# Second half of an output projection done tile by tile, with its split weights resident and the turnings between the tiles

### Which function is being tuned?

```python
h = rmsnorm(x, mix_norm_w)
q, k, v, gu, gv, gate_a, gate_b = split(h @ w_in)
y_a = sliding_window_gqa(q, k, v, rel_bias, sinks) @ w_branch_attn
y_b = chunked_spatial_gating(gelu(gu), gelu(gv), ...) @ w_branch_gmlp
merged = sigmoid(gate_a) * y_a + sigmoid(gate_b) * y_b
x = x + merged @ w_out                              # the change acts here
# peer_ffn, over x2 = rmsnorm(x, ffn_norm_w):
qh = (x2 @ w_q).reshape(S, 8, 256)                  # 8 heads
s1, s2 = qh[..., :128] @ keys_1.T, qh[..., 128:] @ keys_2.T
idx, top_s = top-16 of the sums of the two top-16s  # of 16384 experts
gate = softmax(top_s)
act = gelu(einsum('thkd,td->thk', u_tab[idx], x2)) * gate
x = x + einsum('thk,thkd->td', act, v_tab[idx])
out = rmsnorm(x, final_norm_w)
```

### Which lines change?

The chunks of the right half get split buffers of their own, four high and four low, laid over memory that is free once the branch products are done (so ScalarE waits for `product_done` there, not for a released buffer). The left half stays as it was. The right half is done per token tile: all eight k blocks of tile 0, then of tile 1, and so on, with the turning of tile t - 1 behind the products of tile t. VectorE norms tile t - 1 behind its addition for tile t. The load of the final norm's weights, which lie in the same memory, is moved behind the stores of x2.

```diff
@@ -241,6 +241,8 @@
     m.w_high = at("w_high", [P, SPLITS, CHUNK], ring + 8 * slot, F32R)
     m.w_low = at("w_low", [P, SPLITS, CHUNK], ring + 9 * slot, F32R)
     m.stage = at("stage", [P, STAGES, CHUNK], ring + 10 * slot)
+    m.wo_high = at("wo_high", [P, STAGES, CHUNK], ring, F32R)
+    m.wo_low = at("wo_low", [P, STAGES, CHUNK], ring + 2 * slot, F32R)
     m.x = at("x", [P, GT, D], ring + 12 * slot)
     m.guv = at("guv", [P, GT * D], ring + 14 * slot)
     m.x2 = m.guv.rearrange("p (t d) -> p t d", t=GT)
@@ -432,6 +434,7 @@
         pt_masked = sem("pt_masked")
         pv_done = sem("pv_done")
         sg_done = sem("sg_done")
+        resident_from = (OUT_ROUND * SLOTS - (SLOTS - QKV_CHUNKS)) + STAGES
         branch_in = sem("branch_in")
         merged_ready = sem("merged_ready")
         rms2_ready = sem("rms2_ready")
@@ -622,13 +625,13 @@
 
                         sp.wait_ge(hn_ready, GT)
                         sp.dma_start(par[:, C_MIXW:C_MIXW + D], exp_params[:, E_FFNW:E_FFNW + D]).then_inc(ffnw_in, 16)
-                sp.dma_start(mem.finw, exp_params[:, E_FINW:E_FINW + D]).then_inc(finw_in, 16)
                 for t in range(GT):
                     sp.wait_ge(dve_taken, x2_taken(g, t))
                     sp.dma_start(x2_out[g * GT + t], x2[:, t, :]).then_inc(x2_stored, 16)
                 load_wq(2)
                 sp.wait_ge(x2_stored, 16 * GT)
                 sp.dma_start(xt, x2_out[0]).then_inc(xt_in, 16)
+                sp.dma_start(mem.finw, exp_params[:, E_FINW:E_FINW + D]).then_inc(finw_in, 16)
                 store_scores(0)
                 load_wq(3)
                 store_scores(1)
@@ -775,6 +778,11 @@
                         n = chunk_number(r, s)
 
                         pool.wait_ge(high_ready, g * CHUNKS + (n + 1))
+                        if n >= resident_from:
+                            c = n - resident_from
+                            pool.tensor_tensor(mem.wo_low[:, c, :], stage[:, s % STAGES, :],
+                                               mem.wo_high[:, c, :].bitcast(F32), ALU.subtract).then_inc(split_ready, 1)
+                            continue
                         pool.tensor_tensor(w_low[:, n % SPLITS, :], stage[:, s % STAGES, :],
                                            w_high[:, n % SPLITS, :].bitcast(F32), ALU.subtract).then_inc(split_ready, 1)
 
@@ -1019,7 +1027,7 @@
                     used.append(m)
 
                 pe.wait_ge(merged_ready, g * KO + KO)
-                for half in range(2):
+                for half in range(1):
                     for c in range(STAGES):
                         w = chunk_in(OUT_ROUND, half * STAGES + c, "p (k m) -> p k m", k=2)
                         for t in range(GT):
@@ -1035,11 +1043,21 @@
                             if c == STAGES - 1:
                                 last.then_inc(product_done, 1)
                         used.append(n)
+                for t in range(GT):
+                    n = N_OUT + GT + t
+                    bank_free(n)
+                    pe.wait_ge(split_ready, resident_from + STAGES + STAGES)
+                    for k in range(KO):
+                        tok = [a[:, k, t * P:(t + 1) * P] for a in (merged_high, merged_low)]
+                        w = [a[:, k // 2, k % 2 * GROUP:(k % 2 + 1) * GROUP] for a in (mem.wo_high, mem.wo_low)]
+                        first, last = three(bank[:, n % BANKS, :], tok, w, k == 0, k == KO - 1)
+                    last.then_inc(product_done, 1)
+                    if t > 0:
+                        turn_h2(t - 1)
 
             for g in range(EARLY):
                 group(g, g == FINAL)
-            for t in range(GT):
-                turn_h2(t)
+            turn_h2(GT - 1)
             for head in range(LEAD):
                 ask(2 * head)
                 ask(2 * head + 1)
@@ -1226,6 +1244,10 @@
                     return
                 r, s = divmod(n if n < QKV_CHUNKS else n + SLOTS - QKV_CHUNKS, SLOTS)
                 act.wait_ge(stage_loaded[s % STAGES], stage_loads(g, r, s) * 16 + 16)
+                if n >= resident_from:
+                    act.wait_ge(product_done, g * N_ALL + N_OUT)
+                    act.activation(mem.wo_high[:, n - resident_from, :], stage[:, s % STAGES, :], ACT.Copy).then_inc(high_ready, 1)
+                    return
                 act.wait_ge(split_free, g * CHUNKS + (n + 1))
                 act.activation(w_high[:, n % SPLITS, :], stage[:, s % STAGES, :], ACT.Copy).then_inc(high_ready, 1)
 
@@ -1642,9 +1664,11 @@
                             dve.wait_ge(residual_in[t], 16 * (g + 1))
                         dve.wait_ge(product_done, g * N_ALL + (n + 1))
                         dve.tensor_tensor(x2[:, t, cols], x2[:, t, cols], bank[:, n % BANKS, :], ALU.add).then_inc(dve_taken, 1)
-                dve.wait_ge(ffnw_in, 16)
-                for t in range(GT):
-                    norm_x2(g, t)
+                        if half == 1 and t == 1:
+                            dve.wait_ge(ffnw_in, 16)
+                        if half == 1 and t > 0:
+                            norm_x2(g, t - 1)
+                norm_x2(g, GT - 1)
                 dve.wait_ge(iota_in, 16)
                 for head in range(LEAD):
                     best_of_sets(head)
```

### What did one profiled run look like?

How to read it: one execution, slowest core, us unless ns; L and a number is a source line. 1 busy time by engine, 2 the same in 40 slices (tenths; PEclk the granted TensorE clock), 3 DMA queues, 4 the chain that set the end, 5 groups by cost and what they waited for, 6 DMA issues and landing times.

```text
span 3170.4 us, 24416 instructions
## 1 busy us (share of the span) xinstructions
PE 2819.7 (89%) x7566; PEld 1349.9 (43%) x7566; DVE 2294.7 (72%) x5642; ACT 588.1 (19%) x1126; POOL 1335.6 (42%) x1074
## 2 busy tenths in 40 slices
PE   8999899989999999989999999988777777777777
PEld 6777544434444444434344444433233322332322
DVE  1455376787688888887777777778777777777775
ACT  3321211131123232111112121111111111111110
POOL 2334144343344344443434444444444444444442
PEclk9999899999999999999999999999999999999999
DMA  4214499999999999999999999999999999999996
GB/s 149 80 61 148 166 421 415 410 419 400 397 379 419 420 405 414 419 419 400 418 386 407 415 413 416 410 407 421 422 421 421 422 421 422 411 416 413 421 416 284
DMA packets 187011, 1182.76 MB, mean 373 GB/s; under 512 B 20088, under 2 KB 29568, under 8 KB 53632
## 3 DMA queue, kind: packets, MB, share of 16 engines
q0 software_dynamic: 147456, 1073.81, 82.1%
q1 hardware_dynamic: 39424, 107.39, 9.2%
HBM read 1164.33 MB, written 16.79 MB: 373 GB/s over the span
## 4 chain that ended last, share of the span: by engine, by line
PE 55%; DMA 23%; DVE 14%; issue 5%; POOL 3%; ACT 1%; SPq 0%; DVEq 0%; ACTq 0%; POOLq 0%
PE banks L1176 30%; DMA row<-in_experts,index 22%; PE banks L846 7%; PE banks L1078 5%; DVE row L1784 4%; POOL row L797 3%; PE banks L903 2%; PE banks L904 2%; PE banks L905 2%; PE banks L1090 2%; PE banks L1100 2%; DVE diag L1666 1%; PE banks L1073 1%; PE banks L859 1%; DMA late_gates<-late_gates 1%
## 5 line engine op out<-in xcount | busy, mean ns | idle before, releaser
L1176 PE MATMUL banks<-row,diag 128*128 128x512 f32 x4096 | 1889.6, 614 | 314.8 <-DVE diag L1666 314.8
L797 POOL DMA_INDIRECT row<-in_experts,index x1024 | 1223.4, 1195 | 1591.2 <-PE banks L1176 1464.8
L1784 DVE CUSTOM_DVE_ANT_0 row<-row,hcur 128x1024 f32<-128x1024 f32 x1024 | 1231.9, 1223 | 513.2 <-DMA row<-in_experts,index 487.1
L1176 PEld LDWEIGHTS banks<-row,diag 128*128 128x128 f32 x4096 | 776.9, 195 | 1386.8 <-issue 867.5
L1403 ACT ACTIVATE gelu<-dots 128x2 f32<-128x2 f32 x512 | 104.1, 203 | 2033.8 <-DVE dots L1784 2033.4
L1666 DVE TENSOR_SCALAR diag<-params,gelu,gate 128x128 f32<-128x128 f32 x1024 | 307.1, 343 | 3.5 <-ACT gelu L1403 3.2
L846 PE MATMUL banks<-h2T,wq 128*128 128x512 f32 x512 | 225.2, 598 | 1.1 <-ACT h2T L1237 1.1
L778 POOL TENSOR_TENSOR w_low<-stage,w_high 128x1024 fp32r<-128x1024 f32 x46 | 112.0, 2437 | 209.4 <-ACT w_high L1230 209.4
L1078 PE MATMUL banks<-late_hT,late_stage 128*128 128x512 f32 x400 | 175.8, 592 | 0.3 <-ACT late_hT L1378 0.3
L846 PEld LDWEIGHTS banks<-h2T,wq 128*128 128x128 f32 x512 | 98.2, 192 | 124.7 <-issue 123.2
L1403 ACT ACT_TABLE_LOAD x101 | 129.6, 1283 | 1.8
(11 more groups left out here) (242 smaller groups left out, 1909.0 us busy)
## 6 DMA issues: line engine op xcount, KB each, us to landing
stage<-in_weights SPq DMA_DIRECT2D x38, 512.0 KB, 3.5
late_stage<-in_weights SPq DMA_DIRECT2D x38, 512.0 KB, 7.9
wq<-in_w_query SPq DMA_DIRECT2D x16, 1024.0 KB, 8.3
row<-in_experts,index POOLq DMA_INDIRECT x1024, 16.4
stage<-in_w_out SPq DMA_DIRECT2D x8, 512.0 KB, 3.8
xt<-merged_branches SPq DMA_DIRECT2D x8, 512.0 KB, 10.6
late_x<-in_x SPq DMA_DIRECT2D x8, 512.0 KB, 31.4
out<-xt SPq DMA_DIRECT2D x8, 512.0 KB, 8.0
```

The source lines that it names most:

```text
L797: pool.indirect_dma_start(out=rows[s], out_offset=None, in_=experts_in, in_offset=bass.IndirectOffsetOnAxis(ap=mem.index[:, i % INDEXES, k ...
L1176: last = pe.matmul(y[i // PH % 2][:, c, :], mem.diag[:, n % DIAGS, :], rows[SLOT_OF[n]][:, D + c * GROUP:D + (c + 1) * GROUP], start=False ...
L1784: last = dve.tensor_tensor_reduce(out=u, in0=u, in1=hcur[:, t % 2, :], scale=1.0, scalar=0.0, op0=ALU.mult, op1=ALU.add, accum_out=mem.dot ...
```

### How fast was the old version?

| | before |
|---|---|
| median of 3 runs | 3176.24 us (3173.7 to 3178.99) |
| profiled execution | 3172.16 us, span 3170.4 us |
| mean granted TensorE clock | 0.978 of full speed |
| TensorE matmul busy | 2819.7 us (89%) |
| VectorE busy | 2294.7 us (72%) |
| GpSimd busy | 1335.6 us (42%) |
| ScalarE busy | 588.1 us (19%) |
| chain that ended last | PE 55%, DMA 23%, DVE 14%, issue 5%, POOL 3% |

### What was predicted before the run?

The prediction took a serial chain from projection products through turnings and copies to first queries as the bound. Tail -5.9, turnings and standstills +8.0, split +2.8 us sum to +4.9 us: 3181 us, range 3176 to 3187.

### What happened to the run time?

New time over old: 1.0017, so close to no change.

The change made the kernel a little slower: 3180.74 us median (3175.98 to 3186.88, 20 runs) against 3174.76 us (3170.19 to 3181.16, 20 runs), ratio 1.0017 with a 95% interval of 1.0011 to 1.0023, so 3.5 to 7.3 us. The profiled execution took 3178.26 us against 3172.16 us before.

What follows compares the result with a forecast made beforehand.

Steps and rivals of the forecast that it cites:

- The chain: Projection products, four turnings with ScalarE copies, first queries: claimed serial on TensorE, a shift reaching the end nearly one for one.
- The standstills: Right half, before each turning moved between tiles: TensorE waits 2.1 us for VectorE's late norm, 4.2 us together.
- The split: Start of the right half's tile 0: four GpSimd splits in a row end at 309.8, TensorE ready at 307.0, +2.8 us.
- The saved tail: From last product to first query: only two turnings stay behind, 8.2 us instead of 14.1, saving 5.9 us.
- 1.9 us for each turning moved between the tiles: Right half of the projection: two turnings moved between tiles still cost TensorE their time, 2 x 1.9 us.
- The strongest way to the other side: Same section: norms overlap better and splits come in time, leaving saved tail and moved turnings, -2.1 us, 3174 us.

### Why the prediction came out right, and which of its terms did not

**The main cause.** The change costs 6.0 us by the medians because TensorE stands still for norms that VectorE makes too late. VectorE norms tile t - 1 behind its addition for tile t, so TensorE, which wants to turn tile t - 1 right after the products of tile t, waited 2.17 and 2.27 us between the tiles, and tile 3 behind the second wait took 7.37 us where tile 2 took 5.77, at a mean clock of 0.77. With the norm put right behind its own addition and nothing else altered, the section from the first product to the first query fell from 64.19 to 56.11 us (57.97 before the change) and the kernel took 3173.1 us, level with the kernel before (3174.02 us in that comparison). Putting this one ordering right takes the whole loss away. It is not the only cost: a wait of 2.5 us for the last split and two turnings between the tiles stay, and the shorter tail pays for them.

**The chain was read rightly, as far as it can be resolved.** The forecast held that the section is serial and that the end follows it one for one. Over five changed kernels sections from -2.2 to +6.2 us went with times from -4.2 to +6.0 us, in the same order, and apart by 2.0 us at most, within the 2.9 us that the intervals of the times allow. That the two profiled spans differ by 6.1 us, as the sections do (6.22 us), is partly chance: with both edits made (early norm, and one split given to VectorE) the section was 2.2 us shorter than before and the profiled span 0.7 us longer.

**The standstills.** Forecast 2.1 us each, 4.2 together; measured 4.4 as idle time. With the norm put right behind its own addition both were gone.

**The split.** Forecast 2.8 us of waiting, since GpSimd needs 2.4 us for each of four splits in a row; the trace shows 2.51 us. With one of the four given to VectorE the wait fell to 1.29 us.

**The saved tail.** Forecast -5.9 us; measured 14.08 - 7.66, so -6.4 us. The first of the two remaining turnings took 1.24 us and not 1.98.

**The step that was mis-sized: 1.9 us for each turning moved between the tiles.** It was taken from the tail before, where the turnings took 1.97 us at a mean clock of 0.59. Between the tiles, at the full clock (1.07 and 1.09 us for the eight), the transposes hold the next product back by 0.85 and 0.82 us, 1.7 us together and not 3.8. That made the sum 2.1 us too high. The three breaks in the row of products cost 0.8 us together beyond the waits and turnings; no term stood for that.

**The step that was missing: TensorE's clock.** No term stood for it. Tile 3 ran partly at 1.2 GHz behind the second standstill, which cost 1.6 us (7.37 against 5.77 us of tile 2). The two kernels with the standstills show it (the change; and the change with the fourth split made by VectorE, whose clock was 0.77 from 331.0 to 338.2 us), and the four without them do not: before, with the early norm, with both edits and with all turnings behind the last product the tiles ran at 1.00. So the standstills are the likely cause, by six traces; what else it takes is open, since tile 2 behind the first standstill of 2.17 us ran at 1.00. The Trainium skill, page "TensorE: Matmul & The Clock Gate", section on the HAM clock gate, says that the throttled state is the default and that activity releases it. The trace agrees in so far as tile 3, kept busy, came back to the full clock before its end: its products start 0.43 us apart up to 336.67 and 0.23 us apart behind. A further 1.6 us came from the first chunk of the left half, at a clock of 0.74 where the trace of before has 1.00. Nothing of the change runs ahead of it. With the same 2.69 us of idle time before it, that chunk ran wholly at the full clock in two of the six traces (before, and the fourth split on VectorE) and partly at 1.2 GHz in the other four. So this part can't be put down to the change by these traces; how often each kernel has it was not measured.

So misses cancelled. From the forecast 4.9 us go 2.1 us for the turnings, 0.5 us for the tail and 0.3 us for the split, and 1.6 us for tile 3, 0.8 us for the breaks and 0.2 us for the standstills come on top, which makes 4.6 us. The first chunk's 1.6 us, perhaps not of the change at all, bring it to the 6.2 us of the section. That the forecast of +4.9 us lies within the measured 3.5 to 7.3 us is in part luck.

**What the change could bring.** The strongest way to the other side was forecast as norms that overlap and splits in time, -2.1 us. With the norm right behind its addition and the fourth split made by VectorE the section came to -2.2 us and the kernel to 3169.78 us, ratio 0.9989 (0.9980 to 0.9998). That the two figures agree is chance: in the -2.2 us are 1.6 us of low clock in the first chunk and 1.3 us of a wait for the split that was left, and the turnings cost less than forecast. The turnings between the tiles do gain something once the norm is early: with the order by tiles and all four turnings left behind the last product the section took 59.34 us, with two of them between the tiles and the norm early 56.11 us. The place of the norm in VectorE's program had taken that gain away.

### What carries over to other kernels?

When work of one engine is moved between pieces of another's, check the producer's program order too: here the addition and the norm, placed behind the tile instead of beside it, stood as 2.2 us of idle time on TensorE in each of two rounds, although VectorE had been idle for 4.75 us just before. Take the price of a piece of TensorE work from rows at the clock that it will have in its new place; a turning took 1.97 us in a tail with gaps and held up the next product by under 0.9 us between full tiles. Where operands are made resident to change a loop's order, the consumer now needs the last of them before the first product, so the makers' whole queue counts (four splits in a row, 9.42 us), not the time of one.

### What did the runs show of the hardware?

The same eight transposes took 1.03 to 1.09 us at 2.4 GHz and 1.93 to 1.97 us at 1.2 GHz (granted clock 0.50 over the last turning, before and after).

The price of a gap is not fixed. Behind a standstill of 2.17 us the next tile took 5.77 us, just as with no standstill; behind the next one, of 2.27 us, 7.37 us. The other trace with both standstills has 5.76 and 7.34 us. But behind 2.69 us of idle time the first chunk ran wholly at 2.4 GHz in two traces and partly at 1.2 GHz in four, and behind 3.02 us the last turning took 1.06 us with the early norm and 1.93 us with both edits.

GpSimd can hold up VectorE, and in these traces it is VectorE that pays. The fourth split on VectorE took 3.15 and 3.17 us: it started while GpSimd was at a subtraction of its own and ended 1.08 and 1.09 us behind GpSimd's end. The trace of before has such a case with its counterpart (timelines of VectorE and of GpSimd). Two steps of VectorE on 128x512, both with two inputs in SBUF, follow each other; the second starts 0.2 us after GpSimd's subtraction and ends 0.54 us behind its end:

```profile
152.81 0.69 DVE L1595 TENSOR_TENSOR guv<-guv,params 128x512 f32<-128x512 f32 x1
153.53 2.77 DVE L1596 TENSOR_TENSOR guv<-guv,params 128x512 f32<-128x512 f32 x1
```

```profile
153.33 2.43 POOL L778 TENSOR_TENSOR w_low<-stage,w_high 128x1024 fp32r<-128x1024 f32 x1 [6.11 <-ACT w_high L1230]
```

The copy of 128x512 to fp32r took 2.65 us at 278.46, started with GpSimd's subtraction of 278.44 to 280.84, and 0.43 us at 283.90 with GpSimd idle. GpSimd's three splits took 7.12 us, 2.37 us each, no more than alone. The Trainium skill, page "GPSIMD Engine Reference", section "1. Specifications", lists the SBUF interfaces as shared with VectorE, with contention when VectorE has two SBUF inputs. The two rows of VectorE above, 0.69 and 2.77 us, agree with that.
